# Prompt attention: stick-breaking units interleaved with softmax units, and four PSUM banks of results

### Which function is being tuned?

```python
def stick_breaking(q, k, v, q_pos, k_pos):          # A
    z = einsum(q, k) * D_HEAD ** -0.5
    causal = k_pos[None, :] < q_pos[:, None]
    log_keep = where(causal, log_sigmoid(-z), 0.0)
    log_after = cumsum(log_keep, reverse=True) - log_keep
    a = where(causal, exp(log_sigmoid(z) + log_after), 0.0)
    return einsum(a, v)
# B: softmax(q k + bias) v over the top 128 keys by an indexer's score
# C: o = g0 * softmax(compressed) v + g1 * softmax(selected blocks) v + g2 * softmax(window) v
```

### What does the change do?

The order of the units changes. After each stick unit come four nsa units; the last 8 nsa units follow, and the dsa units come last. A round of the search goes with the second nsa unit after each stick unit. Results have four PSUM banks: two for stick heads, two for the others. The counters of the two kinds (`nth`) replace differences of unit numbers in the waits.

```diff
-    n_stick = len(units)
+    stick = [Unit("stick", ...) for h in range(4) for i in range(4)]
+    dsa = [Unit("dsa", ...) for h in range(6) for i in range(4)]
+    nsa = []
     for h in range(6):
         for i in range(4):
...
+            nsa.append(Unit("slc", ...))
+            nsa.append(Unit("win", ...))
+            nsa.append(Unit("cmp", ...))
+    units = []
+    for n, x in enumerate(stick):
+        units += [x] + nsa[4 * n:4 * n + 4]
+    units += nsa[4 * len(stick):] + dsa
     N = len(units)
+    searching = {5 * n + 2: n for n in range(TOPK_P // 8)}
...
+    bank_of, freed_by = {}, {}
+    for x in units:
+        if x.out not in bank_of:
+            kind = x.kind == "stick"
+            before = [h for h in bank_of if (h < 4) == kind]
+            bank_of[x.out] = (0 if kind else 2) + len(before) % 2
+            earlier = [h for h in before if bank_of[h] == bank_of[x.out]]
+            if earlier:
+                freed_by[x.out] = [units[u].out for u in outs].index(earlier[-1]) + 1
...
-        ov = [s.ps(f"ov{i}", [P, 4, P]) for i in range(2)]
+        ov = [s.ps(f"ov{i}", [P, 4, P]) for i in range(4)]
...
-                        pe.wait_ge(added, x.u - 1)
+                        pe.wait_ge(added, before.nth + 1)
...
-                if 1 <= u <= n_stick:
+                if 1 <= u <= N and units[u - 1].kind == "stick":
                     exp_stick(units[u - 1])
...
-                if u < TOPK_P // 8:
-                    best(u)
+                if u in searching:
+                    best(searching[u])
```

More of the change, by code:

```diff
@@ L1892, in prompt_attention @@
 def prompt_attention(nc, io, kept, keep):
[L1895 to L1898, removed]
-    n_stick = len(units)
+    stick = [Unit("stick", h, i, h, h, h, None, None, True, True) for h in range(4) for i in range(4)]
+    dsa = [Unit("dsa", 4 + h, i, 4 + h, 4 + h // 3, 4 + h // 3, h, None, True, True) for h in range(6) for i in range(4)]
+    nsa = []
     for h in range(6):
         for i in range(4):
[L1902 to L1907, removed]
+            nsa.append(Unit("slc", 10 + h, i, 10 + h, 6 + h // 3, 6 + h // 3, 6 + h, 6 + h, True, False))
+            nsa.append(Unit("win", 10 + h, i, 10 + h, 8 + h // 3, 8 + h // 3, 6 + h, 12 + h, False, False))
+            nsa.append(Unit("cmp", 10 + h, i, 10 + h, h // 3, h // 3, 6 + h, h, False, True))
+    units = []
+    for n, x in enumerate(stick):
+        units += [x] + nsa[4 * n:4 * n + 4]
+    units += nsa[4 * len(stick):] + dsa
     N = len(units)
+    searching = {5 * n + 2: n for n in range(TOPK_P // 8)}
+    n_soft = n_stick = 0
     for u, x in enumerate(units):
         x.u = u
+        if x.kind == "stick":
+            x.nth, n_stick = n_stick, n_stick + 1
+        else:
+            x.nth, n_soft = n_soft, n_soft + 1
     outs = [x.u for x in units if x.last and x.tile == 3]
+    bank_of, freed_by = {}, {}
[7 more added lines that the diff above has]
+                freed_by[x.out] = [units[u].out for u in outs].index(earlier[-1]) + 1
     with ExitStack() as ctx:
@@ L1930, in prompt_attention @@
         block = ctx.enter_context(nc.Block())
-        assert n_stick >= TOPK_P // 8
+        assert max(searching) < min(x.u for x in dsa)
         def padded_before(x):
@@ L1950, in score @@
                     if before.kind == "stick":
-                        pe.wait_ge(added, x.u - 1)
+                        pe.wait_ge(added, before.nth + 1)
                     else:
-                        pe.wait_ge(maxed, before.u - n_stick + 1)
+                        pe.wait_ge(maxed, before.nth + 1)
                 q = kept.qT[:, x.q, x.tile * P:(x.tile + 1) * P]
@@ L1965, in turn @@
                 if x.kind == "stick":
-                    pe.wait_ge(ready_stick, x.u + 1)
+                    pe.wait_ge(ready_stick, x.nth + 1)
                 else:
-                    pe.wait_ge(ready, x.u - n_stick + 1)
+                    pe.wait_ge(ready, x.nth + 1)
                 if x.u >= 2:
@@ L1979, in product @@
                 pe.wait_ge(copied[x.u % 2], x.u // 2 + 1)
-                if x.tile == 0 and x.first and x.out >= 2:
-                    pe.wait_ge(out_done, x.out - 1)
-                to = ov[x.out % 2][:, x.tile, :]
+                if x.tile == 0 and x.first and x.out in freed_by:
+                    pe.wait_ge(out_done, freed_by[x.out])
+                to = ov[bank_of[x.out]][:, x.tile, :]
                 if x.kind == "cmp":
@@ L2018, in normalise @@
                     return
-                pool.wait_ge(rcp_ready, x.u - n_stick + 1)
+                pool.wait_ge(rcp_ready, x.nth + 1)
                 v = view(x)
@@ L2024, in _ @@
                 if u < N and units[u].kind == "win":
-                    pool.wait_ge(turned, u - 3)
+                    if u >= 4:
+                        pool.wait_ge(turned, u - 3)
                     x = units[u]
@@ L2041, in exp @@
                     act.wait_ge(scored, x.u + 1)
-                    if x.u:
-                        act.wait_ge(soft_dve, 4 * x.u)
+                    if x.nth:
+                        act.wait_ge(soft_dve, 4 * x.nth)
                     t = soft[:, 0:x.w]
@@ L2049, in exp @@
                     return
-                act.wait_ge(maxed, x.u - n_stick + 1)
+                act.wait_ge(maxed, x.nth + 1)
                 if x.kind == "win" and x.off:
@@ L2055, in exp_stick @@
             def exp_stick(x):
-                act.wait_ge(soft_dve, 4 * x.u + 4)
+                act.wait_ge(soft_dve, 4 * x.nth + 4)
                 act.activation(view(x), view(x), ACT.Exp).then_inc(exped, 1)
             for u in range(N + 3):
-                if 1 <= u <= n_stick:
+                if 1 <= u <= N and units[u - 1].kind == "stick":
                     exp_stick(units[u - 1])
@@ L2084, in add @@
                     z = sc[x.u % 2][:, 0:x.w]
-                    dve.wait_ge(soft_act, 3 * x.u + 3)
+                    dve.wait_ge(soft_act, 3 * x.nth + 3)
                     dve.scalar_tensor_tensor(t, z, 0.0, t, ALU.max, ALU.add).then_inc(soft_dve, 1)
-                    dve.wait_ge(soft_dve, 4 * x.u + 1)
+                    dve.wait_ge(soft_dve, 4 * x.nth + 1)
                     d = soft[:, x.w - P:x.w]
                     dve.tensor_tensor(d, d, tri, ALU.mult).then_inc(soft_dve, 1)
-                    dve.wait_ge(soft_dve, 4 * x.u + 2)
+                    dve.wait_ge(soft_dve, 4 * x.nth + 2)
                     dve.tensor_tensor_scan(t[:, ::-1], t[:, ::-1], t[:, ::-1], 0.0, ALU.add, ALU.bypass).then_inc(soft_dve, 1)
-                    dve.wait_ge(soft_dve, 4 * x.u + 3)
+                    dve.wait_ge(soft_dve, 4 * x.nth + 3)
                     dve.tensor_tensor(v, z, t, ALU.subtract).then_inc(soft_dve, 1)
-                    dve.wait_ge(soft_dve, 4 * x.u + 4)
+                    dve.wait_ge(soft_dve, 4 * x.nth + 4)
                     dve.nop().then_inc(added, 1)
@@ L2140, in _ @@
                     add(units[u])
-                if u < TOPK_P // 8:
-                    best(u)
-                if u == TOPK_P // 8 - 1:
+                if u in searching:
+                    best(searching[u])
+                if u == max(searching):
                     dve.wait_ge(top_step, TOPK_P // 8 * 6)
@@ L2156, in _ @@
                     to = kept.oT[:, h, :].rearrange("p (m t) -> p m t", m=4)
-                    dve.tensor_tensor(to, to, ov[h % 2][:], ALU.mult).then_inc(out_done, 1)
+                    dve.tensor_tensor(to, to, ov[bank_of[h]][:], ALU.mult).then_inc(out_done, 1)
 def finish(nc, io, kept, keep):
```

### What did one profiled run look like?

The page is one execution under the profiler, slowest core; times in us unless marked ns, Lnnn a source line. Parts: engine busy times, 40 slices in busy tenths (PEclk is TensorE's granted clock), DMA queues, the critical chain, the costliest instruction groups (busy, mean ns, idle before and its releaser), DMA issues. The chain is left out here.

```text
span 3085.1 us, 45189 instructions
## 1 busy us (share of the span) xinstructions
PE 2441.8 (79%) x16080; PEld 1811.7 (59%) x16080; DVE 1049.3 (34%) x1833; ACT 758.6 (25%) x1700; POOL 496.6 (16%) x337
## 2 busy tenths in 40 slices
PE   4899999999949898917877777399788463687996
PEld 2688888888849898912343333155555341455885
DVE  2211111111011313111378888433233139755413
ACT  2000000000011313111144444155454252344001
POOL 4433333333140000000000000000000000133431
PEclk9999999999969999958888888699899655798998
DMA  2433232323293535643399988499897540001323
GB/s 83 168 107 109 101 112 97 112 97 107 120 266 134 190 136 195 199 107 75 103 373 325 321 317 311 130 361 380 285 384 286 202 150 1 1 1 36 122 84 114
DMA packets 306659, 524.76 MB, mean 170 GB/s; under 512 B 63325, under 2 KB 79982, under 8 KB 304030
## 3 DMA queue, kind: packets, MB, share of 16 engines
q1 hardware_dynamic: 272442, 487.95, 46.2%
q10 hardware_dynamic: 31504, 30.06, 3.1%
q0 software_dynamic: 2560, 4.80, 0.5%
HBM read 500.45 MB, written 44.00 MB: 176 GB/s over the span
## 5 line engine op out<-in xcount | busy, mean ns | idle before, releaser
L420 PE MATMUL proj_acc<-proj_w_hi,h_hi 128*128 128x512 f32 (+1 forms) x960 | 370.3, 386 | 16.4 <-POOL proj_w_lo L389 16.4
L421 PE MATMUL proj_acc<-proj_w_hi,h_lo 128*128 128x512 f32 (+1 forms) x960 | 370.3, 386 | 0.0
L422 PE MATMUL proj_acc<-proj_w_lo,h_hi 128*128 128x512 f32 (+1 forms) x960 | 369.8, 385 | 0.0
L389 POOL TENSOR_TENSOR proj_w_lo<-proj_w,proj_w_hi 128x2048 fp32r<-128x2048 f32 (+1 forms) x60 | 272.0, 4535 | 476.6 <-DVE proj_w_hi L358 476.6
L1182 PE MATMUL sb_tp<-kept_consts,sb_k_rows 128*128 128x128 f32 x1024 | 174.8, 317 | 104.7 <-ACT sb_kT L1322 92.3
L358 DVE CAST proj_w_hi<-proj_w 128x2048 fp32r<-128x2048 f32 (+1 forms) x60 | 79.9, 1334 | 484.7 <-PE proj_acc L413 463.0
L1182 PEld LDWEIGHTS sb_tp<-kept_consts,sb_k_rows 128*128 128x128 f32 x1024 | 128.3, 160 | 190.7 <-ACT sb_kT L1322 121.7
L662 PE MATMUL cmp_hp<-cmp_xT,cmp_w 128*128 128x128 f32 x2048 | 230.0, 275 | 0.0
L662 PEld LDWEIGHTS cmp_hp<-cmp_xT,cmp_w 128*128 128x128 f32 x2048 | 229.3, 192 | 0.0
L420 PEld LDWEIGHTS proj_acc<-proj_w_hi,h_hi 128*128 128x128 f32 x960 | 181.0, 188 | 52.6 <-issue 16.9
L444 ACT COPY proj_out<-proj_acc 128x512 f32<-128x512 f32 (+1 forms) x60 | 34.7, 578 | 706.1 <-PE proj_acc L422 706.1
(11 more groups left out here) (396 smaller groups left out, 3644.0 us busy)
## 6 DMA issues: line engine op xcount, KB each, us to landing
cmp_rows<-in_cache_nsa_kv_dram SPq DMA_DIRECT2D x256, 256.0 KB, 5.4
sb_k_rows<-in_cache_sb_kv_dram SPq DMA_DIRECT2D x256, 256.0 KB, 5.2
sb_v_rows<-in_cache_sb_kv_dram SPq DMA_DIRECT2D x256, 256.0 KB, 6.4
dsa_rows<-in_cache_dsa_kv_dram SPq DMA_DIRECT2D x256, 256.0 KB, 4.9
slc_rows<-in_cache_nsa_kv_dram SPq DMA_DIRECT2D x256, 256.0 KB, 5.2
proj_w<-in_w_in_dram SPq DMA_DIRECT2D x56, 1024.0 KB
fin_w<-in_w_out_dram SPq DMA_DIRECT2D x32, 512.0 KB
proj<-proj_out ACTq DMA_DIRECT2D x14, 1024.0 KB, 4.3
```

The source lines that it names most:

```text
L389: pool.tensor_tensor(w_lo[q][:, :, 0:width], w[q][:, :, 0:width], w_hi[q][:, :, 0:width], ALU.subtract).then_inc(lo_made, 1)
L420: pe.matmul(to, h_hi[:, kk, r], w_hi[q][:, k, 0:width], start=(kk == 0), stop=False)
L421: pe.matmul(to, h_lo[:, kk, r], w_hi[q][:, k, 0:width], start=False, stop=False)
L422: last = pe.matmul(to, h_hi[:, kk, r], w_lo[q][:, k, 0:width], start=False, stop=(kk == KT_IN - 1))
```

### How fast was the old version?

| | |
|---|---|
| profiled execution | 3086.89 us, span 3085.1 us |
| busy over the span: PE, DVE, ACT, POOL | 79%, 34%, 25%, 16% |
| 2620 to 2640 us (stick): PE, DVE, ACT busy, granted clock | 10.11, 19.19, 6.70 of 20 us, 0.50 |
| 2740 to 2760 us (nsa): PE, DVE, ACT, POOL busy, granted clock | 15.94, 12.32, 9.19, 7.04 of 20 us, 1.00 |
| stick, DVE, mean of one: L2086, L2090, L2092, L2094 | 483, 292, 824, 491 ns |
| stick, ACT, mean of one: L2046, L2047, L2048, L2057 | 429, 469, 470, 470 ns |
| nsa and dsa, DVE: L2107 (x72, x24), L2121, L2125, L2126 | 380, 549, 150, 164, 164 ns |
| nsa and dsa: ACT L2053 and its read, POOL L2021 | 561, 186, 471 ns |
| DVE L2107 x72: busy, idle before it | 27.4 us, 52.1 us (36.1 of it for PE scores) |

### What was expected?

It took VectorE's queue to bind the stick units and a loop of waits the softmax units; 1.3 us more per group, 21 us over 16 groups, plus some 15 us for the clock, gave 3123 us, range 3080 to 3162.

### Faster or slower?

Run time went up by 1.8%.

The changed kernel takes 3142.24 us (median of 4 runs, 3140.36 to 3146.45) against 3087.55 us for the kernel before on the same chip: 54.7 us more, ratio 1.0176 with a 95% interval of 1.0163 to 1.0189.

What follows compares the result with a forecast made beforehand.

Steps and rivals of the forecast that it cites:

- The sum: Group of one stick unit, one round, four softmax units: 13.3 us before, 14.6 us after, plus some 15 us for clock.
- VectorE's own work: VectorE's steps with their gaps in one group of the new order: about 11 us, estimated from the table's means.
- Direction: Whole kernel: nothing is removed, only overlap can change, queues stay in order; slower 0.70, within 0.2% 0.08, faster 0.22.
- The idle time ahead of the stick's steps: VectorE idles about 1.6 us while the stick's three ScalarE steps (1.4 us) start only after the previous unit's exponential.
- TensorE's lower clock: TensorE with more gaps may run at a lower granted clock, lengthening the softmax units' loops: some 15 us more.
- The refills: Stick's steps and round each delay a reciprocal; TensorE's chain then reruns before VectorE goes on: about 1 us idle each.
- The strongest rival: VectorE stays fed and is the only bound: 11 us a group saves 37 us, giving 3050 us; faster 0.22.

### Why was the prediction right in its mechanism and short in its sizes?

- **The main cause, as measured.** The changed kernel is 54.7 us slower because VectorE waits where it did not before. In the old order a 3.0 us search round on VectorE covered the stick unit's Abs, Exp and Ln on ScalarE. In the new order the round sits elsewhere, and VectorE waits 36.2 us over the 16 stick units for Ln, against nothing before. Another 23.5 us are longer waits for TensorE; together they make 59.7 us, and the two profiled spans differ by 59.3 us. With the round moved to just ahead of the next stick unit the wait for Ln falls to 2.5 us and the kernel takes 3103.1 us, 39 us less; TensorE's granted clock rose with it, from 0.67 to 0.75, so not all of the 39 us is the chain's. The second cause is TensorE's granted clock. It is 0.67 in the stretch where stick and softmax units now alternate (the mixed stretch); before, it was 0.56 in the stick units, where VectorE was the bound, and 0.92 in the softmax units. With filler matmuls in TensorE's idle time the clock is 0.92 and the changed kernel takes 3112.85 us, 29 us less. With both it takes 3088.96 us, and the loss is gone (ratio to the kernel before 1.0003).
- **The sum.** The forecast put a group of one stick unit, one search round and four softmax units at 13.3 us before and about 15.5 us after: 11 us of VectorE's own work, 1.6 us of idle time ahead of the stick's steps, 2 us of refills behind two stalls, and 0.9 us (15 us over 16 groups) for the lower clock. Measured were 17.1 us: 2.3 us ahead of the stick's steps, 3.9 us of VectorE's waits for TensorE (62.5 us over the mixed stretch), and so 10.9 us for the rest. The own work came out as forecast; the waits were too small in both places, and the forecast of 3123 us came out 19 us too low.
- **Direction: right.** The forecast said that nothing is removed, that only overlap can change, and that queues in program order would lose more of it than the new order wins. The control bears it out: leaving out the stick units' Exp and Ln takes 26 us off the changed kernel, with the granted clock nearly where it was (0.69), and nothing off the kernel before.
- **The idle time ahead of the stick's steps: mis-sized.** The forecast gave it 1.6 us per unit, 26 us in all; it is 36.2 us over 15 waits, 2.4 us each. The term counted ScalarE's three steps (1.4 us) and the exponential ahead of them. It left out that the stick's scores come late as well: ScalarE waits for them in 12 of the 16 units, 17.5 us in all, before Abs starts. In one such unit ScalarE waits 2.83 us for the scores, and VectorE 2.56 us for Ln.
- **TensorE's lower clock: mis-sized.** The forecast allowed 15 us. Filler in TensorE's waits gave back 29 us; it changed VectorE's waits for ScalarE little (36.2 to 30.4 us) and those for TensorE much (76.2 to 50.5 us ahead of the softmax units' first step). A stop behind a late reciprocal can be followed by transposes, products and scores at the lower clock (six products took 1.49 us at 0.50 and 0.83 us at 0.99), while VectorE waits for them. About 15 us of the two causes' savings is shared, since 39 and 29 us alone gave 53 us together.
- **The refills: near in sum, but not a price per stall.** The forecast charged about 1 us for each of two refills behind a stall, 2 us a group. With filler holding the clock at 0.92, VectorE's waits for TensorE in the mixed stretch are about 38 us, 2.4 us a group. But putting the round right behind the stick's steps makes one stall of two, and the kernel takes 3141.01 us, against 3142.24 us without that edit. So the number of stalls is not what is paid for; whether the round covers the chain was worth 39 us, with what the clock gained from it.
- **The strongest rival, 3050 us with VectorE always fed, was not near.** Even with the chain covered and the clock at 0.92, the kernel ties with the kernel before (3088.96 us), and VectorE is idle for 50.9 of 190 us against 49.7. Units of two kinds side by side did not by themselves fill VectorE's queue. In that run the trace puts about 42 us of VectorE's idle time in the mixed stretch down to TensorE and 2.5 us to Ln; what would shorten it was not tried.
- **The other part of the change.** Four result banks instead of two: no product of TensorE waits for a bank in either trace. The part was not run alone.

VectorE doing its queue strictly in order is what makes the place of one long step matter here. The Trainium skill says so in "PSUM — Partial Sum Buffer", section "Engine vs sequencer instructions": the queues of ScalarE, VectorE and GpSimd are strict FIFO; the rows of the trace agree, as the reciprocal of the unit ahead comes after the stick's four steps in each of the 15 stick units that have a unit ahead, and in the one shown TensorE stands 2.40 us behind it.

### What carries over to other kernels?

Before you interleave two kinds of units, look for what covers each unit's longest chain through another engine; a long step that seems movable may be that cover, and moving it can cost that chain, and what the chain itself waits for, at every unit (2.4 us here, for three steps of 1.4 us). If a long step must move, put it right ahead of the step that waits for the chain. Price the matmuls of a stretch that will have more stops at the lower of TensorE's two levels, not at the level that they had when they ran closely packed.

### What did the runs show of the hardware that was not expected?

Useless work on TensorE made the kernel faster. Six bf16 matmuls of 512 columns ahead of two waits per group (1.46 us in the wait shown, which still had 2.18 us of idle time left) raised the granted clock of the mixed stretch from 0.67 to 0.92 (a mixture of the levels 1.2 and 2.4 GHz) and saved 29 us of 3142 us.

```profile
2701.85 1.46 PE L1985 MATMUL pa_fill<-kept_sel_e,kept_ident_b 128*128 128x512 bf16 x6
...
2705.49 0.33 PE L1996 MATMUL pa_tp<-kept_consts,pa_logits 128*128 128x128 f32 x1 [2.18 <-POOL pa_logits L2042]
```

The Trainium skill, "TensorE: Matmul & The Clock Gate", Part 1, states that the default is the throttled state and that activity releases it; the clock of 0.67 without filler and 0.92 with it agrees.
